# Attention by pairs of heads in two array halves, bias added by TensorE, head norms in four quarters

**Profiler page.** How to read it: one execution, slowest core, us unless ns; L and a number is a source line. 1 busy time by engine, 2 the same in 40 slices (tenths; PEclk the granted TensorE clock), 3 DMA queues, 4 the chain that set the end, 5 groups by cost and what they waited for, 6 DMA issues and landing times.

```text
span 3553.4 us, 41262 instructions
## 1 busy us (share of the span) xinstructions
PE 3145.4 (89%) x17590; PEld 2567.0 (72%) x17590; DVE 1692.0 (48%) x2667; ACT 989.6 (28%) x1496; POOL 85.1 (2%) x131
## 2 busy tenths in 40 slices
PE   7988779899879879998988889999999989876899
PEld 7974467777669858886634568887788868773798
DVE  5684262367566543324244443333433243775554
ACT  3312221122234332223203332222322223322443
POOL 0012100000000000000000000000000000000000
PEclk9998889899989989999968999999999999888999
DMA  5549733343234412223100012223222223000253
GB/s 196 191 132 312 249 117 119 107 142 120 96 110 166 134 62 101 89 90 111 66 24 1 1 57 97 95 82 105 82 100 81 97 99 131 24 27 1 85 176 132
DMA packets 63641, 373.56 MB, mean 105 GB/s; under 512 B 11337, under 2 KB 12841, under 8 KB 28577
## 3 DMA queue, kind: packets, MB, share of 16 engines
q1 hardware_dynamic: 53744, 350.77, 28.9%
q0 software_dynamic: 7376, 19.62, 1.8%
q10 hardware_dynamic: 2336, 0.52, 0.1%
HBM read 365.16 MB, written 3.29 MB: 104 GB/s over the span
## 4 chain that ended last, share of the span: by engine, by line
PE 82%; DVE 11%; ACT 3%; DMA 3%; issue 2%; POOL 0%; ACTq 0%; DVEq 0%; POOLq 0%
PE bank L274 17%; PE bank L276 17%; PE bank L275 17%; PE bank L1202 3%; DMA ring<-in_ada_s 2%; PE bank L2047 2%; PE bank L789 2%; PE bank L581 2%; PE bank L2539 1%; PE bank L2532 1%; PE bank L2063 1%; PE bank L1987 1%; DVE w_lo L261 1%; PE bank L1290 1%; PE bank L1790 1%
## 5 line engine op out<-in xcount | busy, mean ns | idle before, releaser
L261 DVE TENSOR_TENSOR w_lo<-ring,w_hi 128x1024 fp32r<-128x1024 f32 (+3 forms) x527 | 572.0, 1093 | 708.7 <-ACT w_hi L253 707.3
L274 PE MATMUL bank<-x_hi,w_hi 128*128 128x256 f32 (+1 forms) x2480 | 842.6, 340 | 58.5 <-DVE x_lo L340 36.6
L275 PE MATMUL bank<-x_lo,w_hi 128*128 128x256 f32 (+1 forms) x2480 | 836.3, 337 | 0.0
L276 PE MATMUL bank<-x_hi,w_lo 128*128 128x256 f32 (+1 forms) x2480 | 836.2, 337 | 0.0
L253 ACT CAST w_hi<-ring 128x1024 fp32r<-128x1024 f32 (+3 forms) x527 | 491.3, 943 | 911.7 <-PE bank L276 812.7
L274 PEld LDWEIGHTS bank<-x_hi,w_hi 128*128 128x128 f32 x2480 | 473.1, 191 | 114.5 <-issue 24.2
L275 PEld LDWEIGHTS bank<-x_lo,w_hi 128*128 128x128 f32 x2480 | 473.1, 191 | 50.1 <-issue 1.2
L276 PEld LDWEIGHTS bank<-x_hi,w_lo 128*128 128x128 f32 x2480 | 473.1, 191 | 49.6
L274 PE MATMUL bank<-u_hi,w_hi 128*128 128x512 f32 (+1 forms) x704 | 263.9, 375 | 3.1 <-DVE w_lo L261 3.0
L276 PE MATMUL bank<-u_hi,w_lo 128*128 128x512 f32 (+1 forms) x704 | 255.4, 363 | 0.0
L275 PE MATMUL bank<-u_lo,w_hi 128*128 128x512 f32 (+1 forms) x704 | 255.3, 363 | 0.0
(11 more groups left out here) (527 smaller groups left out, 4173.3 us busy)
## 6 DMA issues: line engine op xcount, KB each, us to landing
ring<-in_ada_s SPq DMA_DIRECT2D x40, 1024.0 KB, 10.1
ring<-in_conv_in SPq DMA_DIRECT2D x32, 1024.0 KB, 4.8
ring<-in_ada_r SPq DMA_DIRECT2D x32, 1024.0 KB, 5.0
ring<-in_f00a SPq DMA_DIRECT2D x22, 1024.0 KB, 4.9
ring<-in_f01a SPq DMA_DIRECT2D x22, 1024.0 KB, 4.9
ring<-in_f10a SPq DMA_DIRECT2D x22, 1024.0 KB, 4.9
ring<-in_f11a SPq DMA_DIRECT2D x22, 1024.0 KB, 4.9
ring<-in_ple SPq DMA_DIRECT2D x32, 640.0 KB, 3.9
```

What stands on the lines that cost most here:

```text
L261: dve.tensor_tensor(fr(lo[:, 0:w]), self.ring[:, c % NS, at:at + w], hi[:, 0:w], SUB).then_inc(*self.lo_done.up())
L274: pe.matmul(out, wh, xh, start=start and k == 0, stop=False)
L275: pe.matmul(out, wh, xl, start=False, stop=False)
L276: mm = pe.matmul(out, wl, xh, start=False, stop=stop and end)
```

**Old kernel.**

| what | value |
|---|---|
| time, median of 3 | 3557.62 us (3549.48 to 3557.98) |
| the profiled execution's time | 3554.67 us |
| its span | 3553.4 us |
| granted TensorE clock, mean of the span | 0.932 |
| PE / PEld busy | 3145.4 us (89%) / 2567.0 us (72%) |
| DVE / ACT busy | 1692.0 us (48%) / 989.6 us (28%) |
| chain that ended last | PE 82%, DVE 11%, ACT 3%, DMA 3%, issue 2% |

**Computes.**

```python
def blocked_attention(q, k, v, scale):
    ...
    def one_block(qi):
        sc = jnp.einsum('bqhgd,bkhd->bhgqk', qi, k, preferred_element_type=jnp.float32) * scale
        p = jax.nn.softmax(sc, axis=-1).astype(v.dtype)
        return jnp.einsum('bhgqk,bkhd->bqhgd', p, v)
...
        aq = rms_norm(aq.reshape(b, n, A_HEADS, HEAD_DIM), a_qn)
...
        bk = rms_norm(jnp.concatenate([kv[..., :B_NOPE], bk_rope], axis=-1), b_kn)
...
        s_win = jnp.einsum('bchd,brcwhd->bhcrw', q_row, k_win, preferred_element_type=jnp.float32) * scale + bias[None].astype(jnp.float32)
        s_ctx = jnp.einsum('bchd,bnhd->bhcn', q_row, k_ctx, preferred_element_type=jnp.float32) * scale
        p = jax.nn.softmax(jnp.concatenate([s_win.reshape(b, h, GRID_W, n_win), s_ctx], axis=-1), axis=-1).astype(v.dtype)
```

**Modification.** A unit becomes a pair: both heads of a tile. The score matmuls of the two heads take rows 0 to 63 and 64 to 127 (the rotary parts rows in quarters of 32) and write to two banks, so the masked queries and their multiplications are gone; the products with the values of both heads alternate between the two column halves. On TensorE the product of the pair before last now comes before the transposes. VectorE takes the two maxima, one negation, one reciprocal and two divisions for a pair. In "cd" the bias is multiplied by 8 where the mask is added to it, and the identity matmul adds it to the scores in PSUM. There is one run for each attention: two of 16 pairs in "ab", one of 8 in "cd". `HeadNorm` spreads its sums over four groups of 32 columns and the factors over four groups of 32 rows, with four banks in place of three, and in "ab" 13 of the 17 sums move ahead of a projection. The selector constants are filled in for all four quarters.

```diff
+TURNS, SHARED = (0, 1, 2, 3, 0, 1, 2, 3, 0), (0, 1, 2, 3, 0, 0, 0, 1, 1, 0, 1, 2, 2, 3, 3, 2, 3)
...
+    def sums(self, first, n):
+        m, pe, nt = self.m, self.m.nc.tensor, self.nt
+        quarters = [self.quarter[t] for t, _ in self.squares]
+        for i in range(first, first + n):
+            (t, sq), q = self.squares[i], quarters[i]
+            mm = pe.matmul(m.bank[4][ROWS * q:ROWS * q + ROWS, 0:nt], self.sel[:, ROWS * t:ROWS * t + ROWS], sq,
+                           start=q not in quarters[:i], stop=q not in quarters[i + 1:])
+        if first + n == len(self.squares):
+            mm.then_inc(*self.sig.sums.up())
...
-                if i >= 3:
-                    pe.wait_ge(*g.scaled.at(i - 2))
+                if i >= 4:
+                    pe.wait_ge(*g.scaled.at(i - 3))
                 t = self.outs[i][0]
-                pe.matmul(m.bank[i % 3][:, 0:nt], self.back[0:ROWS, P * t:P * t + P], self.rs,
+                rows = slice(ROWS * self.quarter[t], ROWS * self.quarter[t] + ROWS)
+                pe.matmul(m.bank[i % 4][:, 0:nt], self.back[rows, P * t:P * t + P], self.rs[rows, :],
                           start=True, stop=True).then_inc(*g.brought.up())
...
     def tensor(self, n):
...
+        m, g, pe, pairs = self.m, self.sig, self.m.nc.tensor, self.pairs
+        if n < len(pairs):
+            d, u = n % 2, pairs[n]
             if n >= 2:
...
+                pe.wait_ge(*g.exp.at(2 * n - 2))
+            last = len(u.q[0]) - 1
+            for c in range(last + 1):
+                for e in range(2):
+                    mm = pe.matmul(m.bank[2 * d + e][:, 0:u.nk], u.q[e][c], u.k[e][c], start=c == 0,
+                                   stop=c == last and u.bias is None, skip_group_check=u.bias is not None)
+            for e in range(2 if u.bias else 0):
+                mm = pe.matmul(m.bank[2 * d + e][:, 0:T], m.ident, u.bias[e], start=False, stop=True,
+                               skip_group_check=True)
             mm.then_inc(*g.scored.up())
...
+        if n >= 2:
+            u, d = pairs[n - 2], n % 2
+            pe.wait_ge(*g.pt.at(2 * n - 2))
+            if u.free:
+                pe.wait_ge(*g.closed.at(u.free))
             for k in range(u.nk // P):
...
+                for e in range(2):
+                    mm = pe.matmul(u.out[e], u.v[e][k], self.pt[:, d, e, P * k:P * k + P], start=k == 0,
+                                   stop=k == u.nk // P - 1)
             mm.then_inc(*g.summed.up())
+        if 0 <= n - 1 < len(pairs):
+            u, d = pairs[n - 1], (n - 1) % 2
+            for e in range(2):
+                pe.wait_ge(*g.divided.at(2 * n - 1 + e))
+                if n >= 2:
+                    pe.wait_ge(*g.pt.at(2 * n - 3 + e))
+                for k in range(u.nk // P):
+                    mm = pe.transpose(m.bank[4 + e][:, P * k:P * k + P], self.pr[:, d, e, P * k:P * k + P], m.ident)
+                mm.then_inc(*g.turned.up())
     def scalar(self, n):
...
+        m, g, act, pairs = self.m, self.sig, self.m.nc.scalar, self.pairs
+        if n < len(pairs):
+            d, u = n % 2, pairs[n]
             act.wait_ge(*g.negated.at(n + 1))
             if n >= 2:
...
+                act.wait_ge(*g.turned.at(2 * n - 2))
+            for e in range(2):
+                act.activation(self.pr[:, d, e, 0:u.nk], m.bank[2 * d + e][:, 0:u.nk], ACT.Exp,
+                               bias=self.st[:, d, 1, e:e + 1], scale=self.scale,
+                               accum_out=self.st[:, d, 2, e:e + 1]).then_inc(*g.exp.up())
+        if 0 <= n - 1 < len(pairs):
+            u, d = pairs[n - 1], (n - 1) % 2
+            for e in range(2):
+                act.wait_ge(*g.turned.at(2 * n - 1 + e))
+                if n >= 3:
+                    act.wait_ge(*g.summed.at(n - 2))
+                act.copy(self.pt[:, d, e, 0:u.nk], m.bank[4 + e][:, 0:u.nk]).then_inc(*g.pt.up())
+        if n >= 2 and pairs[n - 2].close:
+            dst, src = pairs[n - 2].close
             act.wait_ge(*g.summed.at(n - 1))
...
+            act.copy(dst, src).then_inc(*g.closed.up())
...
     def vector(self, n):
-        m, g, dve, V, units, st = self.m, self.sig, self.m.nc.vector, self.m.V, self.units, self.st
-        if 0 <= n - 1 < len(units):
-            u, d = units[n - 1], (n - 1) % 2
-            dve.wait_ge(*g.exp.at(n))
-            dve.reciprocal(st[:, d, 3:4], st[:, d, 2:3]).then_inc(*V.did())
+        m, g, dve, V, pairs, st = self.m, self.sig, self.m.nc.vector, self.m.V, self.pairs, self.st
+        if n < len(pairs):
+            d, u = n % 2, pairs[n]
+            dve.wait_ge(*g.scored.at(n + 1))
+            for e in range(2):
+                dve.reduce_max(st[:, d, 0, e:e + 1], m.bank[2 * d + e][:, 0:u.nk], AX).then_inc(*V.did())
             dve.wait_ge(*V.done())
-            dve.tensor_scalar(self.pr[:, d, 0:u.nk], self.pr[:, d, 0:u.nk], st[:, d, 3:4], None,
-                              MUL).then_inc(*g.divided.up())
-        if n < len(units):
-            d, u = n % 2, units[n]
-            src, scale = m.bank[d][:, 0:u.nk], self.scale
-            dve.wait_ge(*g.scored.at(n + 1))
-            if u.bias is not None:
-                src, scale = self.sb[:, d, 0:u.nk], 1.0
-                dve.wait_ge(*V.done())
-                dve.scalar_tensor_tensor(self.sb[:, d, 0:T], m.bank[d][:, 0:T], self.scale, u.bias, MUL,
-                                         ADD).then_inc(*V.did())
-                dve.tensor_scalar(self.sb[:, d, T:u.nk], m.bank[d][:, T:u.nk], self.scale, None,
-                                  MUL).then_inc(*g.biased.up())
+            dve.tensor_scalar(st[:, d, 1, :], st[:, d, 0, :], -self.scale, None, MUL).then_inc(*g.negated.up())
+        if 0 <= n - 1 < len(pairs):
+            u, d = pairs[n - 1], (n - 1) % 2
+            dve.wait_ge(*g.exp.at(2 * n))
+            dve.reciprocal(st[:, d, 3, :], st[:, d, 2, :]).then_inc(*V.did())
             dve.wait_ge(*V.done())
-            dve.reduce_max(st[:, d, 0:1], src, AX).then_inc(*V.did())
-            dve.wait_ge(*V.done())
-            dve.tensor_scalar(st[:, d, 1:2], st[:, d, 0:1], -scale, None, MUL).then_inc(*g.negated.up())
-Unit = namedtuple("Unit", "q k nk v out bias free close", defaults=(None, 0, None))
+            for e in range(2):
+                dve.tensor_scalar(self.pr[:, d, e, 0:u.nk], self.pr[:, d, e, 0:u.nk], st[:, d, 3, e:e + 1], None,
+                                  MUL).then_inc(*g.divided.up())
+Pair = namedtuple("Pair", "q k nk v out bias free close", defaults=(None, 0, None))
...
+    def pairs(rope):
+        out = []
+        for n in range(4):
+            i, p, bk = n // 2, n % 2, bank[6 + n % 2]
+            half = [slice(64 * e, 64 * e + 64) for e in range(2)]
+            quarter = [slice(64 * p + 32 * e, 64 * p + 32 * e + 32) for e in range(2)]
+            at = P * n if rope else 0
+            v = [[(b.BV if rope else b.AV)[:, tb, at + 64 * e:at + 64 * e + 64] for tb in range(4)] for e in range(2)]
+            for qb in range(4):
+                k0 = 0 if qb < 2 else T
+                qs = slice(P * qb, P * qb + P)
+                if rope:
+                    q = [(BQN[half[e], n, qs], BQR[quarter[e], i, qs]) for e in range(2)]
+                    k = [(BKN[half[e], n, k0:N], BKR[quarter[e], i, k0:N]) for e in range(2)]
+                else:
+                    q, k = [(AQ[half[e], n, qs],) for e in range(2)], [(AK[half[e], 0, k0:N],) for e in range(2)]
+                out.append(Pair(q, k, N - k0, [v[e][k0 // P:] for e in range(2)], [bk[half[e], qs] for e in range(2)],
+                                free=max(0, n - 1) if qb == 0 else 0,
+                                close=(b.att[:, n + 4 * rope, :], bk[:, :]) if qb == 3 else None))
+        return out
...
+        pe.wait_ge(*before.got.at(2))
+        pe.wait_ge(*s.sq.at(5))
+        norm.sums(0, 13)
...
+        norm.sums(13, 4)
...
-        for j, (rope, i, run) in enumerate(heads):
-            if j:
-                dve.wait_ge(*heads[j - 1][2].sig.pair.at(2))
-            for p in range(2):
-                for e in range(2):
-                    op = dve.tensor_scalar(qm[:, p, 0, e, :], (BQN if rope else AQ)[:, 2 * i + p, :],
-                                           col("half", e), None, MUL)
-                    if rope:
-                        op = dve.tensor_scalar(qm[:, p, 1, e, :], BQR[:, i, :], col("quart", 2 * p + e), None, MUL)
-            op.then_inc(*s.masked.up())
-            for n in range(steps):
+        for run in runs:
+            for n in range(run.steps):
...
-        tt(pairs, pairs, bc(flat(b.nm), 8), ADD).then_inc(*V.did())
+        every = b.bias.rearrange("p a b c -> p a (b c)")
+        dve.scalar_tensor_tensor(every, every, 8.0, bc(flat(b.nm), 8), MUL, ADD).then_inc(*s.biased_in.up())
```

(155 more changed lines are left out.)

6 lines of the change are left out of this document (removed).

**Estimate beforehand.** The prediction took the attentions to be bound by the round from scores to transposes, with TensorE's turn in it. Savings of 54, 10, 8 and 6 us, near 78, less 10 for waits, gave 3490 us, range 3455 to 3530.

**Outcome.** Faster: a run takes 3.1% less time than it did.

The changed kernel takes 3445.96 us (median of 4 runs, 3443.66 to 3447.81) against 3554.28 us of the kernel before. The ratio is 0.9693, with a 95% interval of 0.9682 to 0.9705, so the kernel became 3.1% faster, some 108 us.

What follows compares the result with a forecast made beforehand.

Steps and rivals of the forecast that it cites:

- unseen waits: Whole kernel: 10 us taken off the summed saving of near 78 us, for waits the prediction could not see.
- The change halves the number of rounds: Attentions: the round from scores through maximum, exponential, division and transposes bounds them; half as many rounds, 214 us against 258.
- no engine was full: Three attention stretches, 258 us: no engine is full; in the first PE is busy 75.9 of 92 us.
- the attention term: Three attentions: 214 us against 258, with 10 us of masking and restarts gone too, so 54 us saved.
- ends: First attention: 8 us for the ends, beside 66 us for its pairs.
- VectorE's part of a pair with 512 keys: Attentions: two maxima of 0.69 us and two divisions of 0.49, with small operations and gaps about 3.0 us.
- The overlapped scores: Attentions, 512 keys: two score matmuls of 0.87 us in separate halves overlap, about 1.3 us with the ends.
- masks and restarts: Attentions: masking and restarts disappear, 10 us saved, part of the 54 us.
- The norm term: Head norms: savings of 10 us for sums, 8 for bringing back and 6 for the third mixer's norms.
- bringing the factors back: Norm stretch of 40 us at half clock, PE busy 37: only tiles without rotation overlap, 8 us saved.
- halves of the rows overlap: Attention scores: two matmuls in separate row halves should overlap; no trace showed it, quartered columns did, 143 ns against 435.
- The way to slower: Attentions: TensorE at half clock, halves not overlapping, pairs about 7.7, 11 and 9 us, kernel near 3590 us; slower 0.03.

**Why the prediction was right in direction and wrong in size.**

The prediction named 3490 us with a range of 3455 to 3530; the time is 3445.96 us, below the range. Faster was given 92 chances in 100, and faster it was. The change was expected to save 78 us, less 10 for unseen waits; it saved 108.

**The main cause of the gain is that TensorE's turn between VectorE's divisions and the next maxima became short in the attentions, where 80 of the 107 us were gained by the chains of the two profiles (264.8 us of attentions became 184.5).** Two things shortened it. The value product left the chain, since a pair's maxima and divisions on VectorE, 2.5 us for 512 keys, are long enough to hide it: with the transposes put back ahead of the product, and nothing else, the kernel took 3498.3 us, 52.4 more. Of that, 36 us are the products, which took 47 us of the chain there against 11; the rest is mostly clock, as the scores and transposes of the first two attentions took 18 us longer at a granted clock of 0.77 than at 0.94 and 0.91. And the two heads' scores overlap in the two halves of the array's rows: with the scores of both heads over all 128 rows, one after the other, it took 3467.4 us, 21.5 more. With both undone it took 3515.2 us, 69.3 more; against the kernel with the scores alone undone, putting the product back cost 47.8 us there, at granted clocks of 0.90 and 0.97 in the first two attentions.

**Less work on TensorE was not enough by itself.** With both undone PE was busy 133.0 us in the first two attentions, against 166.2 before, and they took 189.1 us against 198.3, less by no more than the 9.9 us that the masks had on the chain. But the products' overlap in the two column halves may be needed for them to fit under VectorE's work: with the products issued one head after the other the kernel took 3450.0 us, 4 more, yet two thirds of that overlap remained. How much of the gain hangs on it stays open.

**"The change halves the number of rounds" was not the reason.** The prediction gave this as what the change does to the bound. With pairs kept, but the product back in TensorE's turn and the scores not overlapped, the attentions took 250.2 us against 264.8 before, and 12 of those 14.6 us were the multiplications that masked the queries. The longer rounds cost what their smaller number saved. But the pairs are needed: the kernel before with the product put first ran at 0.9997 of its time (0.9987 to 1.0006). The prediction also said that no engine was full; in the second attention PE was busy 90.0 of 101 us before, and with the product put first it ran there for steps on end without a pause. What pairs give is work on VectorE to hide the product under, and two independent matmuls to overlap.

**The step that failed is the size of the attention term.** The prediction put 66 us and 8 of ends (where a run fills and empties) for the first attention, about 85 for the second and 55 for the third, 214 in all; they took 60.8, 76.7 and 47.0, or 184.5. With the masks, the attentions saved 80.3 us where 54 were forecast, which is 26 of the 40 us that the forecast missed. Three figures of the term were too high. VectorE's part of a pair with 512 keys was put at 3.0 us, and it is 2.47 in the timeline (1841.59 to 1844.06): the prediction added gaps that a single unit showed, but two maxima in a row, and the reciprocal behind the negation, leave almost none. The overlapped scores were put at 1.3 us and took 1.08. With these, four pairs took 14.36 us in the first attention (from the maxima at 1837.78 to those at 1852.14) for the 16.6 that the prediction implies, by my estimate 4.3 and 2.9 us for a pair with 512 and 256 keys in place of 5.0 and 3.3 (a pair of the third attention, 5.38 us, less 1.07 of bias matmuls gives the 4.3). The ends of a run were put at 8 us; the first attention has 60.8 - 4 x 14.36 = 3.4.

**The 10 us taken off for waits not seen were not there.** Without them the forecast would have been 3480 us, still above the result. Some of the 10 us for masks and restarts, put beside the attention term, were counted twice: half of the masks' 12 us lay inside the 258 us of attentions from which the 214 were subtracted.

**The norm term held.** The prediction had 10 us for the norm's sums, 8 for bringing the factors back and 6 in "cd". The chains show 10.0, 7.5 and 8.9; the kernel with the old norms took 3477.6 us, 31.6 more, with a scatter of 8 us among its runs. It was right that only tiles without rotation gain in the bringing back: five factors in a row took 8.8 us of the chain before and take 5.4, while a rotated tile's links, 2.0 and 1.15 us, are unchanged.

**That halves of the rows overlap was assumed from quarters of the columns, and it held.** Both heads' scores against 512 keys take 1.08 us of the chain in halves, what one head's alone took before (1.07), and 1.73 one after the other in the whole array, 1.6 times as long. The Trainium skill, on the page "TensorE: Matmul & The Clock Gate" in the part on packing small matmuls, says that matmuls in distinct row groups run at the same time and reports 3.07 times for four of them. The trace agrees in kind, with 1.6 times for the two row halves. In columns, the norm's sums went from 14.8 us in one quarter to 5.6 in four, 2.6 times.

**The way to slower did not come about.** The prediction feared half clock and no overlap. The granted clock of the three attentions was 0.94, 0.91 and 0.96, against 0.86, 0.93 and 0.91 before. A part of the 32.5 us that the first attention gained may be that clock; no run separates it.

**What to carry to other kernels.**

Where several engines pass one tile around, read from the chain of waits which of an engine's operations stand between another engine's output and its next input, and issue all the others after those: the same 40 products made up 47 us of the chain in one place and 11 in the other. Fewer, larger rounds pay only if the larger round has work that hides something; check for each operation whether a long enough stretch of another engine's work lies beside it. Overlap of matmuls in parts of the array pays on the chain (21.5 us for the scores); off it there is room before a longer operation counts: with 8.8 us more of TensorE's time in the products of the first two attentions, these grew by 3.4.

**What the runs showed of the hardware.**

The granted clock differed between kernels that do almost the same. With the product ahead of the transposes the first two attentions ran at 0.94 and 0.91; with the transposes first, at 0.77 and 0.77, with 54.0 of 82.3 and 74.9 of 103.1 us busy on PE; with the transposes first and the scores over all rows, at 0.90 and 0.97. So some 18 of the 52.4 us were clock, which a price from full-clock rows can't give: the expectation was 36 us at most. The order alone doesn't set the clock, as the last of these kernels shows; what does is not shown.

In the stretch where the norm's factors are brought back by matmuls of 32 rows, the granted clock was 0.50 before, with PE busy 37.07 of 40 us, and 0.54 after, with 33.17 of 40.5 (0.50 in its last 32 us, with PE busy 31.04): a long busy stretch of such matmuls ran at 1.2 GHz in both kernels. The attentions begin at that clock; in the kernel after, the first group of four score instructions with 512 keys took 2.10 us, where a later one took 1.08.

Losing the overlap of the scores cost less than their summed price, 21.5 us instead of 26 by the measured 0.65 and 0.22 us a pair (twice that in the second attention), and in the second attention the granted clock rose from 0.91 to 1.00 in that run.

Matmuls in the two column halves overlapped even when all of one head's were issued ahead of the other's, as in the kernel with the products one head after the other. With four instructions a head the second head's first started 0.01 us after the first head's, and the eight took 0.66 us, as with the heads alternating; with eight a head it started 0.49 us behind, and the sixteen took 1.58 us for 1.09.
